# Gate projections as seven half-size products instead of eight

## The edit

Each gate is split into 2 x 2: input rows in two halves, features in two halves, and the 288 tokens in two halves of 144. The eight products of half size that this gives are replaced by seven, over sums and differences of token quarters and of weight quarters. VectorE makes four sums of weight quarters per gate in place in the weights' ring slots (128x2048 each), five operations for the sums of tokens per layer, and adds or subtracts each product out of PSUM into the gates; ScalarE copies the first three. The fourteen products of a layer go to the places that held sixteen feature blocks, each as two halves (p = 0, 1), one in each of banks 6 and 7. The four pieces of a gate's weights are loaded one after the other.

```diff
-GATE_AT = {("ss",): [("ga", 0), ("ga", 1)], ("lat",): [("ga", 2)],
-           ("A", 0, 1): [("ga", 3)], ("A", 0, 3): [("ga", 4)], ("ks", 0): [("ga", 5)], ("o", 0): [("ga", 6)],
-           ("A", 1, 1): [("ga", 7)], ("A", 1, 3): [("gb", 0)], ("ks", 1): [("gb", 1)], ("o", 1): [("gb", 2)],
-           ("A", 2, 0): [("gb", 3), ("gb", 4)], ("ks", 2): [("gb", 5)], ("o", 2): [("gb", 6), ("gb", 7)]}
+SEVEN = (4, 5, 3, 2, 7, 1, 6)
+SEVEN_WEIGHTS = {1: (1, 1), 2: (0, 0), 3: (1, 0), 4: (0, 0), 5: (1, 1), 6: (1, 0), 7: (0, 1)}
+SUM_OF = {2: 1, 7: 2, 1: 3, 6: 4}
+def seven_of(name, *ms):
+    return [(name, m, p) for m in ms for p in range(2)]
+GATE_AT = {("ss",): seven_of("ga", 4, 5), ("lat",): seven_of("ga", 3),
+           ("A", 0, 1): seven_of("ga", 2), ("A", 0, 3): seven_of("ga", 7), ("ks", 0): seven_of("ga", 1), ("o", 0): seven_of("ga", 6),
+           ("A", 1, 1): seven_of("gb", 4), ("A", 1, 3): seven_of("gb", 5), ("ks", 1): seven_of("gb", 3), ("o", 1): seven_of("gb", 2),
+           ("A", 2, 0): seven_of("gb", 7, 1), ("ks", 2): seven_of("gb", 6)}
...
 (TensorE)
-                    for name, f in GATE_AT.get(place, []):
-                        by_features(layer, (name, f), f % 4, [(name, f // 4, 0), (name, f // 4, 1)], xT)
+                    for name, m, p in GATE_AT.get(place, []):
+                        n = piece_number(layer, (name,) + SEVEN_WEIGHTS[m])
+                        arrived(n)
+                        pe.wait_ge(forms_out, layer + 1)
+                        if m in SUM_OF:
+                            pe.wait_ge(half_sums, summed_halves(layer, name, m))
+                        w = slot(n).rearrange("p (c n) -> p c n", c=4)
+                        b = open_bank((layer, name, m, p))
+                        for u in range(2):
+                            f = 2 * p + u
+                            for c in range(4):
+                                ins = mm(b[:, S * u:S * u + S], w[:, c, P * f:P * f + P], seven_tokens[m][c], c == 0, c == 3)
+                        done(ins)
...
 (VectorE, after the latent rows)
+                dve.tensor_tensor(xc_parts[0], quarter(1, 0)[:, 0:2, :], quarter(0, 0)[:, 0:2, :], ALU.subtract)
+                dve.tensor_tensor(xc_parts[1], quarter(1, 0)[:, 2:4, :], quarter(0, 0)[:, 2:4, :], ALU.subtract)
+                step(dve.tensor_tensor(xb, quarter(1, 0), quarter(1, 1), ALU.subtract))
+                step(dve.tensor_tensor(xa, quarter(0, 0), xb, ALU.subtract))
+                dve.tensor_tensor(xd, quarter(0, 1), xa, ALU.subtract).then_inc(forms_out, 1)
+                def gates_at(*place):
+                    for name, m, p in GATE_AT.get(place, []):
+                        key = (layer, name, m, p)
+                        if m == 4:
+                            continue
+                        job_done(dve, key)
+                        if m in (5, 3):
+                            dve.wait_ge(gate_copied, copied_gates(layer, name, m, p))
+                        before = SEVEN[SEVEN.index(m) - 1]
+                        job_read(dve, (layer, name, before, p))
+                        to = {5: [(0, 0, ALU.subtract)], 3: [(0, 1, ALU.add)], 2: [(1, 0, ALU.add), (1, 1, ALU.subtract)],
+                              7: [(0, 0, ALU.add)], 1: [(0, 0, ALU.add), (1, 1, ALU.add)], 6: [(1, 1, ALU.add)]}[m]
+                        for i, j, op in to:
+                            g = seven_gate(name, i, j, p)
+                            ins = dve.tensor_tensor(g, g, seven_bank(key), op)
+                        emptied(ins, key)
+                def sum_halves(name, *ms):
...
+                        dve.tensor_tensor(w[to], w[a], w[b], ALU.add).then_inc(half_sums, 1)
...
+                sum_halves("ga", 2, 7)
+                gates_at("ss")
                 key = (layer, "PTs", 1)
                 job_done(dve, key)
                 emptied(dve.tensor_copy(probT_s[:, 2:4, :], bank(key)[:, :].rearrange("p (k t) -> p k t", k=2)), key)
+                sum_halves("ga", 1)
...
                 def place_part(t, j):
                     n = NT[t]
+                    gates_at("A", t, j)
                     key = (layer, "A", t, j)
                     job_done(dve, key)
...
                         products(t, k)
+                        if t == 0 and k == 3:
+                            gates_at("lat")
+                            sum_halves("ga", 6)
...
                         levels(t + 1)
                     else:
                         place_part(2, 0)
+                    if t == 1:
+                        sum_halves("gb", 2, 7, 1)
+                    gates_at("ks", t)
+                    if t == 1:
+                        sum_halves("gb", 6)
+                    gates_at("o", t)
```

More of the change, by code:

```diff
@@ L143, in weight_pieces @@
     out += [("g", 0), ("g", 1)]
-    for j in range(2):
-        out += [("ga", j, 0), ("ga", j, 1), ("gb", j, 0), ("gb", j, 1)]
+    out += [(name, j, h) for name in ("ga", "gb") for j in range(2) for h in range(2)]
     out += [(w, j) for w in ("bra", "brb") for j in range(2)]
@@ L319, in last_use @@
         return (name,) + LATE_PLAIN[3]
-    if name in ("ga", "gb", "bra", "brb"):
+    if name in ("ga", "gb"):
+        return (name, {(0, 0): 1, (0, 1): 7, (1, 0): 6, (1, 1): 6}[key[1:]], 1)
+    if name in ("bra", "brb"):
         return (name, 4 * key[1] + 3)
@@ L540, in build, with quarter, tiles, seven_gate @@
         mT = xT
+        S = T // 2
+        def quarter(i, k):
+            return xT[:, 4 * k:4 * k + 4, S * i:S * i + S]
+        def tiles(a):
+            return a.rearrange("p (c t) -> p c t", t=S)
+        xa = tiles(lbr[:, 40:40 + 4 * S])
+        xb = tiles(lbr[:, 40 + 4 * S:40 + 8 * S])
+        xc_parts = [tiles(lbr[:, 40 + 8 * S:40 + 10 * S]), tiles(early[:, 4 * T:4 * T + 2 * S])]
+        xd = tiles(early[:, 4 * T + 2 * S:4 * T + 6 * S])
+        whole = lambda a: [a[:, c, :] for c in range(4)]
+        seven_tokens = {1: whole(xa), 2: whole(quarter(1, 1)), 3: whole(quarter(0, 0)), 4: whole(xb), 5: whole(quarter(0, 1)),
+                        6: [part[:, c, :] for part in xc_parts for c in range(2)], 7: whole(xd)}
+        def seven_gate(name, i, j, p):
+            pair = gate_pair((0 if name == "ga" else FEATURES // 2) + 2 * j + p)
+            return pair.rearrange("p (u t) -> p u t", u=2)[:, :, S * i:S * i + S]
         acc = carve(0, 2, D)
@@ L667, in build @@
         more_read = sem("more_read")
+        forms_out = sem("forms_out")
+        half_sums = sem("half_sums")
+        gate_copied = sem("gate_copied")
         block = ctx.enter_context(nc.Block())
@@ L684, in bank, with seven_bank, summed_halves, copied_gates @@
             return banks[book.bank(key)]
+        def seven_bank(key):
+            return bank(key)[:, 0:T].rearrange("p (u t) -> p u t", u=2)
+        def summed_halves(layer, name, m):
+            return 8 * layer + 4 * (name == "gb") + SUM_OF[m]
+        def copied_gates(layer, name, m, p):
+            return 8 * layer + 4 * (name == "gb") + 2 * (m == 3) + p + 1
         def further_passes(eng, layer, turn, body, each_pass=None):
@@ L1714, in gates_at @@
                 def gates_at(*place):
-                    for name, f in GATE_AT.get(place, []):
-                        key = (layer, name, f)
+                    for name, m, p in GATE_AT.get(place, []):
+                        key = (layer, name, m, p)
+                        if m not in (4, 5, 3):
+                            continue
                         job_done(act, key)
-                        emptied(act.copy(dict(ga=gate_a, gb=gate_b)[name][f], bank(key)[:, 0:T]), key)
+                        if m == 4:
+                            act.copy(seven_gate(name, 0, 0, p), seven_bank(key))
+                            emptied(act.copy(seven_gate(name, 1, 0, p), seven_bank(key)), key)
+                        else:
+                            act.copy(seven_gate(name, 0 if m == 5 else 1, 1, p), seven_bank(key)).then_inc(gate_copied, 1)
                 for h in range(HH):
@@ L1852, in gate_values @@
                     for k in pairs:
-                        for i in (2 * k, 2 * k + 1):
-                            job_read(act, (layer, "ga" if i < FEATURES else "gb", i % FEATURES))
+                        job_read(act, (layer, "ga" if k < 4 else "gb", 6 if k // 2 % 2 else 1, k % 2))
                         act.activation(gate_pair(k), gate_pair(k), ACT.Sigmoid).then_inc(early_gates, 1)
@@ L2101, in _ @@
                                                      kn_row[0:n, :], ALU.mult, ALU.mult), key)
+                for t in range(3):
+                    job_read(dve, (layer, "tx", t, 1))
+                dve.tensor_tensor(xc_parts[0], quarter(1, 0)[:, 0:2, :], quarter(0, 0)[:, 0:2, :], ALU.subtract)
+                dve.tensor_tensor(xc_parts[1], quarter(1, 0)[:, 2:4, :], quarter(0, 0)[:, 2:4, :], ALU.subtract)
+                step(dve.tensor_tensor(xb, quarter(1, 0), quarter(1, 1), ALU.subtract))
@@ new lines, in sum_halves @@
```

(14 more changed lines are left out.)

## The program it belongs to

```python
proj = x @ lp['w_in']
cq, ckv, kr, f_pre, q_pre, i_pre, g_pre, ga, gb = jnp.split(proj, np.cumsum(SPLITS)[:-1].tolist(), axis=-1)
...
merged = jax.nn.sigmoid(ga) * (a @ lp['w_br_a']) + jax.nn.sigmoid(gb) * (o @ lp['w_br_b'])
x = layernorm(DN_ALPHA * x + merged @ lp['w_out'], lp['ln1_g'], lp['ln1_b'])
moe_out = hier_moe(x, lp['w_rg'], lp['w_re'], lp['w1'], lp['w3'], lp['w2'])
```

## The kernel as it stood

| | before |
|---|---|
| median of 3 runs | 1529.96 us (1529.62 to 1530.68) |
| span of the profiled execution | 1528.1 us |
| TensorE busy | 1285.5 us, 84% |
| VectorE busy | 403.9 us, 26% |
| ScalarE busy | 284.9 us, 19% |
| DMA, 340 to 380 us | 430 GB/s |
| 140 to 180 us: TensorE, VectorE, ScalarE busy | 40.0, 27.4, 16.4 us |
| 180 to 220 us: TensorE, VectorE, ScalarE busy | 40.0, 16.8, 15.1 us |
| 220 to 260 us: TensorE, VectorE, ScalarE busy | 40.0, 10.7, 11.5 us |

### Profiler output for the unedited kernel

One profiled execution on the slowest core, in us unless ns is written; L12 is line 12 of the kernel. 1 busy time (PEld: TensorE's weight loads), 2 busy tenths in 40 slices (PEclk: granted clock), 3 DMA queues, 4 the chain that ended last, 5 costly groups with the idle time before them and its releaser, 6 DMA issues.

```text
span 1528.1 us, 20304 instructions
## 1 busy us (share of the span) xinstructions
PE 1285.5 (84%) x8528; PEld 723.5 (47%) x8529; DVE 403.9 (26%) x1027; ACT 284.9 (19%) x712; POOL 54.0 (4%) x94
## 2 busy tenths in 40 slices
PE   6999999999788767767799999999997886667655
PEld 4766887554332322322276678766442332223211
DVE  4142633542111101001133446245311111011003
ACT  2342522021001101000044434212111011010001
POOL 1300000000000000000022010000000000000000
PEclk9999999999898878788899999999998988788778
DMA  9503434999999999999972043579999999999994
GB/s 332 164 1 111 173 117 180 396 367 429 429 431 429 431 429 430 430 429 431 376 245 84 15 149 120 179 249 392 382 430 430 429 432 429 431 427 432 430 425 167
DMA packets 78799, 488.78 MB, mean 320 GB/s; under 512 B 7216, under 2 KB 13296, under 8 KB 49648
## 3 DMA queue, kind: packets, MB, share of 16 engines
q1 hardware_dynamic: 74240, 476.47, 75.9%
q0 software_dynamic: 4464, 10.93, 2.4%
HBM read 484.48 MB, written 2.89 MB: 319 GB/s over the span
## 4 chain that ended last, share of the span: by engine, by line
PE 61%; DMA 34%; DVE 3%; issue 1%; SPq 1%; ACT 0%; POOL 0%; DVEq 0%
PE bank L1036 59%; DMA ring<-in_w_e_down 12%; DMA ring<-in_w_e_up 9%; DMA ring<-in_w_e_gate 5%; DMA arena<-in_w_e_gate 4%; DMA arena<-in_w_e_up 4%; PE bank L1086 2%; DMA ring<-in_w_in 1%; DVE arena L2153 0%; SPq L933 0%; DVE arena L2041 0%; DVE x_sb L2050 0%; ACT xT L1642 0%; DVE small L2490 0%; DVE arena L2073 0%
## 5 line engine op out<-in xcount | busy, mean ns | idle before, releaser
L1036 PE MATMUL bank<-arena 128*32 128x512 f32 (+11 forms) x2808 | 572.3, 541 | 174.5 <-DMA ring<-in_w_e_up 71.0
L1036 PE MATMUL bank<-ring,arena 128*32 128x512 f32 (+4 forms) x1360 | 422.1, 650 | 32.3 <-DMA arena<-in_w_e_gate 15.7
L1036 PEld LDWEIGHTS bank<-arena 128*32 128x32 f32 (+6 forms) x2808 | 211.0, 137 | 441.1 <-issue 436.3
L1036 PE MATMUL bank<-ring,xT 128*32 128x128 f32 (+5 forms) x1536 | 237.5, 364 | 1.4 <-ACT xT L1642 1.1
L1036 PE MATMUL bank<-xT,ring 128*128 128x288 f32 x768 | 191.8, 407 | 0.0
L1036 PEld LDWEIGHTS bank<-ring,xT 128*32 128x32 f32 (+1 forms) x1536 | 121.6, 137 | 100.9 <-issue 90.5
L1036 PEld LDWEIGHTS bank<-ring,arena 128*32 128x32 f32 (+1 forms) x1360 | 108.5, 131 | 121.1 <-issue 114.4
L1036 PEld LDWEIGHTS bank<-xT,ring 128*128 128x128 f32 x768 | 143.7, 190 | 37.9
L1036 PE MATMUL bank<-arena,x_sb 128*128 128x128 f32 (+1 forms) x768 | 99.7, 282 | 1.4 <-DVE arena L2373 0.8
L1036 PEld LDWEIGHTS bank<-arena,x_sb 128*128 128x128 f32 (+1 forms) x768 | 90.5, 190 | 19.4 <-issue 12.7
L1036 PE MATMUL bank<-cst,arena 128*32 128x512 f32 x144 | 90.5, 788 | 0.0
(11 more groups left out here) (232 smaller groups left out, 877.7 us busy)
## 6 DMA issues: line engine op xcount, KB each, us to landing
arena<-in_w_e_up SPq DMA_DIRECT2D x34, 2048.0 KB, 32.1
arena<-in_w_e_gate SPq DMA_DIRECT2D x28, 2048.0 KB, 27.0
ring<-in_w_e_gate SPq DMA_DIRECT2D x24, 2048.0 KB, 25.1
ring<-in_w_e_up SPq DMA_DIRECT2D x20, 2048.0 KB, 24.7
arena<-in_w_e_down SPq DMA_DIRECT2D x20, 2048.0 KB, 22.4
ring<-in_w_e_down SPq DMA_DIRECT2D x18, 2048.0 KB, 25.2
ring<-in_w_in SPq DMA_DIRECT2D x32, 1024.0 KB, 9.4
arena<-in_w_e_gate SPq DMA_DIRECT2D x16, 1024.0 KB, 14.1
```

Source lines behind the costliest of these rows:

```text
L1036: return pe.matmul(out, lhsT, rhs, start=first, stop=last, skip_group_check=True)
```

## A guess before measuring

TensorE was taken to bound the dense part: waits of some 14 to 15 us against 7.9 gained lose 6.5 us a layer, 13 in all, giving 1543 us, range 1531 to 1553.

## On the chip

Change in run time: +0.93%.

The changed kernel takes 1543.69 us (median of 4, 1542.35 to 1544.53) against 1529.79 us before (1529.27 to 1530.68): slower by 13.9 us, ratio 1.0093, 95% interval 1.0081 to 1.0105.

What follows compares the result with a forecast made beforehand.

Steps and rivals of the forecast that it cites:

- The way to the other side: Dense part: VectorE's sums run faster or idle times swallow them; 2 x 7.4 us come off, 1515 us; faster 0.12.

## Afterwards

### Why the prediction was right, and where it missed

The main cause: each of the seven products of a gate takes two PSUM banks, and only two were set aside for the gates, so TensorE can't begin a product until VectorE has emptied the one just ahead, which VectorE does in its own order, behind levels, weight sums and additions. In the first layer TensorE waits 8.6 us, and three products at a low granted clock (0.50 for part of them) take 5.7 us longer; in the second it is 10.2 and 4.4 us. The missing products save 7.9 us a layer. With four banks for the products, and four in place of six for the other jobs of the stretch, while every engine did the same work in the same order, the kernel took 1516.26 us, where the change as made took 1543.69 and the kernel before 1529.

- *A product of 32 records at 144 columns takes 4.0 us, fourteen 56 us, and the gain is the two blocks missing at the end, 7.9 us a layer.* Right: undisturbed products took 3.9 us, and with four banks the whole change gave 13.0 us, 6.5 a layer, with 0.8 us of waits left.
- *A sum of weight quarters takes about 2.4 us, an addition out of PSUM 0.4.* Nearly: 2.288 us and 0.449. The first agrees with the Trainium skill, "VectorE: DVE Perf Modes", section on the errata of SBUF-source operations, whose formula for a float32 tensor_tensor gives 2.291 us for 2048 elements.
- *The levels of tile 0 run 2.5 us late.* Missed: 161.81 in place of 161.15, and TensorE itself 0.35 early, so 1.0 us. The sums are a little shorter, and VectorE's short waits for ScalarE within the levels (1.7 us before, 0.5 after) swallowed the rest.
- *Product 7 of the first gate is emptied near 181, so TensorE waits 6 us there and 2 to 3 us ahead of the next.* This step failed in size and place: product 7 was emptied from 178.9 to 179.7. TensorE had waited 1.5 us ahead of product 7 already, for the emptying of product 2, which I had left out; then 1.6 us ahead of product 1, and 0.3 ahead of product 6 (in the second layer 1.5, 1.3 and 1.8). Counted by when product 6 starts, tile 0 lost 6.6 us in place of 8 to 9: 1.5 ahead of product 7, and 5.1 between the starts of products 7 and 6, which lie 15.9 us apart in both layers and 10.8 in the kernel before.
- *Three sums stand ahead of emptying product 3 in tile 1: about 4 us there and 1 to 2 more in tile 2.* Right: 4.4 and 1.1 us. With the sums moved behind the emptying the kernel took 1532.16 us; with the sums cut to 8 elements 1530.68 (that leaves them out), against 1543.69 as changed.
- *What no step had:* a wait can also cost the clock. In the waits or just behind them the grant fell from 1.00 to 0.50, and products took up to 6.4 us in place of 3.9. In tile 0 this cost next to nothing, as the slow products filled time in which TensorE would have waited for VectorE: in the second layer product 1 ran at full speed, and product 6 started no earlier. In tile 1 it cost 2.5 us: with the wait of tile 1 filled with useless matmuls the product behind it took 4.0 us, and the kernel 1540.63. The first layer's loss is so 6.6 in tile 0, 4.4 and 1.1 of waits behind it, 2.5 by the clock and 1.3 of small things, 15.9 us, where 14 to 15 were forecast. The total came right in part by luck: tile 0 was put some 2 us too high, and the clock was not in the sum.
- *What a layer loses reaches the end almost whole.* Right: 15.3 us at the second layer's output projection, 13.6 at the end.
- *The way to the other side: VectorE empties the banks in time, and the time is 1515 us.* It didn't come about here, but its price was right: 1516.26 us with four banks.

The Trainium skill ("Perfetto Trace Analysis", Optimizing Tensor Performance, Matmuls) says that independent matmul groups should rotate through different banks, so that the evacuation of one overlaps the matmuls of the next. The traces agree: with two banks in turn, both taken by each product, TensorE waited 8.6 us for their emptying in the first layer, and with four banks 0.2.

What stays open: when ScalarE emptied the banks in VectorE's stead (with VectorE's additions made on other data) the kernel took 1530.49 us, as TensorE then waited 2.4 us for ScalarE, which stands behind VectorE's levels. How much of the 27 us each place of waiting is worth by itself was tried only for tile 1. And why the grant fell behind one wait of 1.5 us and not behind another is not shown.

### What to carry to other kernels

When filler work for TensorE is cut into pieces that take more banks, count for each piece which one must be emptied before it can open, and look up in the trace when the emptying engine comes to that one in its own order. Idle time of the emptying engine elsewhere doesn't help, and sharing out the banks anew may be worth more than making its work less. A wait of TensorE is to be charged with the slow matmuls behind it too, unless the next start is set by another engine anyway: there the slow matmuls only stand where a wait would have been.

### What the runs showed of the hardware that I had not expected

- Waits much alike cost very differently. In the changed kernel products of 32 records took 5.44 us behind 1.54 us of waiting and 5.67 behind 1.55, at a grant of 0.50 for part of them, yet 4.1 behind 1.09, and 4.0 behind 1.34 in the second layer. With the later order of sums in tile 1, the product behind the same 1.54 us wait took 4.0 us, and the next, behind 3.01 us, 6.7. In that run too the windows show 0.50 behind the wait that hurt, and 1.00 behind the other.
- TensorE's intervals at 128x128 float32 weights followed the columns down to 144: 0.122 us for 144 columns against 0.250 for 288, so that half the columns and twice the weight loads cost next to nothing.
